# Splitting the merge and output projection weights on ScalarE and VectorE instead of GpSimd

**Trace summary.** How to read it: one execution, slowest core, us unless ns; L and a number is a source line. 1 busy time by engine, 2 the same in 40 slices (tenths; PEclk the granted TensorE clock), 3 DMA queues, 4 the chain that set the end, 5 groups by cost and what they waited for, 6 DMA issues and landing times.

```text
span 1938.4 us, 23402 instructions
## 1 busy us (share of the span) xinstructions
PE 1824.0 (94%) x8520; PEld 1496.0 (77%) x8520; DVE 1150.1 (59%) x1236; ACT 711.1 (37%) x932; POOL 627.7 (32%) x291
## 2 busy tenths in 40 slices
PE   7789989999679997999999998999999999999997
PEld 2778878888568876877888785888888888888886
DVE  2956277766541377777111317999999898534423
ACT  3620365556600015777000203544444444212202
POOL 0524477677454473553444462000000000000000
PEclk9889889999889997999999999999999999999999
DMA  7686112121124530001222251222222223732312
GB/s 268 185 304 217 49 42 66 57 62 46 38 66 151 173 76 11 1 0 44 65 75 66 79 165 49 87 87 82 91 88 76 87 76 100 247 114 60 112 41 97
DMA packets 191791, 184.24 MB, mean 95 GB/s; under 512 B 10632, under 2 KB 170992, under 8 KB 189424
## 3 DMA queue, kind: packets, MB, share of 16 engines
q1 hardware_dynamic: 178176, 163.98, 26.1%
q10 hardware_dynamic: 13552, 19.40, 3.4%
HBM read 142.99 MB, written 35.13 MB: 92 GB/s over the span
## 4 chain that ended last, share of the span: by engine, by line
PE 74%; DVE 14%; ACT 3%; issue 3%; DMA 3%; POOL 2%; ACTq 1%; SPq 0%; DVEq 0%; POOLq 0%
PE acc L871 16%; PE acc L872 16%; PE acc L873 16%; PE gp L871 8%; PE gp L873 8%; PE gp L872 7%; DVE pt_lo L2047 2%; DVE smax L2017 2%; PE gp L915 1%; DMA qs<-qf 1%; DVE yq L2000 1%; DVE qs L1997 1%; ACTq L1498 1%; DVE y_lo L1963 1%; PE gp L1005 1%
## 5 line engine op out<-in xcount | busy, mean ns | idle before, releaser
L871 PE MATMUL acc<-hx_hi,whi_both 128*128 128x512 f32 x704 | 277.0, 393 | 12.5 <-POOL wlo_both L710 4.7
L872 PE MATMUL acc<-hx_lo,whi_both 128*128 128x512 f32 x704 | 276.1, 392 | 0.0
L873 PE MATMUL acc<-hx_hi,wlo_both 128*128 128x512 f32 x704 | 275.5, 391 | 0.0
L708 POOL TENSOR_TENSOR whi_both<-wst,ones 128x1024 fp32r<-128x1024 f32 x66 | 180.0, 2728 | 281.8 <-PE acc L873 255.6
L710 POOL TENSOR_TENSOR wlo_both<-wst,whi_both 128x1024 fp32r<-128x1024 f32 x66 | 193.8, 2936 | 5.2
L871 PEld LDWEIGHTS acc<-hx_hi,whi_both 128*128 128x128 f32 x704 | 133.4, 189 | 41.6 <-POOL wlo_both L710 5.4
L873 PEld LDWEIGHTS acc<-hx_hi,wlo_both 128*128 128x128 f32 x704 | 133.4, 189 | 28.3
L872 PEld LDWEIGHTS acc<-hx_lo,whi_both 128*128 128x128 f32 x704 | 133.5, 190 | 26.8
L871 PE MATMUL acc<-y_hi,whi_both 128*128 128x512 f32 x256 | 101.1, 395 | 25.5 <-DVE y_lo L1963 25.5
L871 PE MATMUL acc<-T_hi,fac_hi 128*128 128x512 f32 x264 | 102.8, 389 | 0.3 <-DVE fac_lo L2198 0.3
L873 PE MATMUL acc<-T_hi,fac_lo 128*128 128x512 f32 x264 | 102.7, 389 | 0.0
(11 more groups left out here) (322 smaller groups left out, 4611.8 us busy)
## 6 DMA issues: line engine op xcount, KB each, us to landing
wst<-in_w_in SPq DMA_DIRECT2D x52, 512.0 KB, 4.0
wrest<-in_w_mod SPq DMA_DIRECT2D x8, 2048.0 KB, 10.5
wst<-in_w_up SPq DMA_DIRECT2D x26, 512.0 KB, 4.5
ffn_row_scratch<-ca SPq DMA_DIRECT2D x24, 512.0 KB, 2.6
wst<-in_w_down SPq DMA_DIRECT2D x32, 384.0 KB, 3.4
g_in<-ffn_row_scratch SPq DMA_DIRECT2D x24, 512.0 KB, 6.8
wup<-in_w_up SPq DMA_DIRECT2D x22, 512.0 KB, 4.9
wmod<-in_w_mod SPq DMA_DIRECT2D x8, 1024.0 KB, 13.4
```

Of the source, the lines that this page charges most:

```text
L708: nc.gpsimd.tensor_tensor(whi[s][:, 0:kc, :], wst[s][:, 0:kc, :], ones_of(kc), mult).then_inc(S["w_hi"], 1)
L871: mm(out_ap, w_h, x_h, start=first, stop=False)
L872: mm(out_ap, w_h, x_l, start=False, stop=False)
L873: return mm(out_ap, w_l, x_h, start=False, stop=last)
```

**Old kernel.**

- median of 3 runs: 1939.41 us (1929.91 to 1940.6)
- profiled execution: 1940.24 us, span 1938.4 us
- TensorE busy: 1824.0 us, 94%
- VectorE busy: 1150.1 us, 59%
- ScalarE busy: 711.1 us, 37%
- GpSimd busy: 627.7 us, 32%
- mean granted TensorE clock: 0.971
- `whi` copies on GpSimd: 66, 180.0 us, mean 2.73 us
- `wlo` differences on GpSimd: 66 (and 12 more on another line), 193.8 us, mean 2.94 us
- TensorE, 965 to 1040 us (merge): busy 75.00 of 75.00 us
- TensorE, 1087 to 1101 us (start of the output projection): busy 10.26 of 14.00 us

**Reference program.**

```python
y = jax.nn.sigmoid(g_rnn) * (y_rnn @ w_o_rnn) + jax.nn.sigmoid(g_attn) * (y_attn @ w_o_attn)
x = x + g1 * (y @ w_out)
hx2 = modulate(rms_norm(x, norm2_w), sh2, sc2)      # then the feed-forward
```

**Patch.** The sixteen weights from the second merge step to the second output weight, the remaining output weights and the first two up-projection weights are no longer split by GpSimd: ScalarE makes `whi` and VectorE `wlo`, at given places in their programs. GpSimd keeps the additions of squares. The load of the second output weight is issued ahead of the wait for the merge's end.

```diff
@@ the load queue
             for m in range(KC):
-                load_w(col(w_out, 0, m), W_S5 + m)
+                if m != 1:
+                    load_w(col(w_out, 0, m), W_S5 + m)
                 if m == 0:
+                    load_w(col(w_out, 0, 1), W_S5 + 1)
                     sp.wait_ge(S["merged"], KC)
@@ GpSimd
-            with pool.Fori(0, KC) as i:
-                split_w(W_S4 + 2, last_use=A_S4, per=2, i=i)
-                split_w(W_S4 + 3, last_use=A_S4 + 1, per=2, i=i)
...
-            for m in range(KC):
-                if m < KC - 2:
-                    split_w(W_S5 + m + 2, last_use=A_S5 + m)
-                else:
-                    split_w(W_S6 + m - (KC - 2), last_use=A_S5 + m)
-                if m < KC - 1:
-                    add_square(m)
+            for m in range(KC - 1):
+                add_square(m)
@@ ScalarE
+            def high_weight(n0, a0, per=0, i=0):
+
+                wait(act, w_loaded[n0 % 2], 16 * (n0 // 2 + 1) + 16 * (per // 2) * i)
+                full(act, a0, per, i)
+                act_of(whi[n0 % 2][:, :, :], wst[n0 % 2][:, :, :], ACT.Copy).then_inc(S["w_hi"], 1)
+
+            def branch_weights(m, s, i):
+                high_weight(W_S4 + 2 * s + 2, A_S4 + 2 * s, 4, i)
+                high_weight(W_S4 + 2 * s + 3, A_S4 + 2 * s + 1, 4, i)
+
             for s in range(2):
                 merge_gate(A_S4, s, s, None)
+                branch_weights(s, s, 0)
             with act.Fori(1, KC // 2) as i:
                 for s in range(2):
                     merge_gate(A_S4, 2 * i + s, s, (S["merged"], 2 * i + s - 1))
+                    branch_weights(2 * i + s, s, i)

             full(act, A_S4 + 14)
             for c in range(KC):
...
             for m in range(KC - 1):
+                high_weight(W_S5 + m + 2, A_S5 + m)
                 slot_read(act, A_S5 + m)
                 if m:
                     act.wait_ge(S["ssx_done"], m)
                 act_of(sqb[:, :], yq[:, m, :], ACT.Square).then_inc(S["sqx_done"], 1)
+            high_weight(W_S6 + 1, A_S5 + KC - 1)
             act.wait_ge(S["ssx_done"], KC - 1)
@@ VectorE
+            def low_weight(n0, per=0, i=0):
+
+                wait(dve, S["w_hi"], n0 + 1 + per * i)
+                v.tensor_tensor(wlo[n0 % 2][:, :, :], wst[n0 % 2][:, :, :], whi[n0 % 2][:, :, :], sub).then_inc(S["w_ready"], 1)
+
             dve.wait_ge(S["z_lo_s"], KC)
             for s in range(2):
+                low_weight(W_S4 + 2 * s + 2)
                 merge(s, s)
+                low_weight(W_S4 + 2 * s + 3)
             with dve.Fori(1, KC // 2 - 1) as i:
                 for s in range(2):
+                    low_weight(W_S4 + 2 * s + 2, 4, i)
                     merge(2 * i + s, s, i)
+                    low_weight(W_S4 + 2 * s + 3, 4, i)
+            low_weight(W_S4 + 2 * KC - 2)
             merge(KC - 2, 0, KC // 2 - 1)
+            low_weight(W_S4 + 2 * KC - 1)
+            low_weight(W_S4 + 2 * KC)

             for c in range(KC - 1):
                 low(hx_lo, yq, hx_hi, "mg_hi", "mg_lo", c)
             merge(KC - 1, 1, KC // 2 - 1)
             low(hx_lo, yq, hx_hi, "mg_hi", "mg_lo", KC - 1)
+            low_weight(W_S4 + 2 * KC + 1)
             dve.wait_ge(S["mg_lo"], KC)
             for m in range(KC):
                 slot, last = (A_S5 + m) % 2, m == KC - 1
                 dve.wait_ge(xr_loaded[m % 2], 16 * (m // 2 + 1))
+                if not last:
+                    low_weight(W_S5 + m + 2)
...
+            low_weight(W_S6 + 1)
             link(v.tensor_tensor(sh_diff[:, :], rest[:, 1, KQ:], rest[:, 1, 0:KQ], sub))
```

**Predicted.** TensorE was taken to bound both stages touched, with their ends deciding. 6.7 us at the hand-over, 1.0 at the second norm and about 1 for the clock gave 8.7 us, so 1948 us, range 1940 to 1954.

**After the run.** Run time went up by 0.57%.

| | before | after |
|---|---|---|
| median of 15 runs each (lowest to highest) | 1937.15 us (1928.4 to 1940.6, and one of 4675.6) | 1947.54 us (1938.48 to 1949.72) |
| ratio, with its 95% interval | 1 | 1.0057 (1.0041 to 1.0073) |
| span of the profiled execution | 1938.4 us | 1945.8 us |
| GpSimd busy, instructions | 627.7 us, 291 | 503.4 us, 243 |
| TensorE, first to last product of the merge (start of its first matmul to start of its last) | 911.18 to 1085.17: 173.99 us | 909.46 to 1083.44: 173.98 us |

The kernel became slower by about 11 us (0.57% of 1937), between 8 and 14 by the interval, which reaches to both sides of half a per cent. In the two traces the difference is 7.4 us, because the profiled execution of after came to the merge 1.72 us sooner (909.46 against 911.18), ahead of everything that was changed.

What follows compares the result with a forecast made beforehand.

Steps and rivals of the forecast that it cites:

- nothing would be won inside the merge: Merge loop: each product takes about 10.9 us and the next weight's split is ready well before, so moving splits shortens no wait.
- the copy of the second output weight on ScalarE's queue: Hand-over to output projection: chunk copies start near 1086.6 instead of 1075.6; second output product near 1107.2, 6.7 us lost.
- The sum: Whole kernel: 6.7 us at the hand-over, 1.0 at the second norm and about 1 for the clock, 8.7 us.
- the last chunk: Hand-over: seven low parts end near 1096.1; the last merge, its copy and low part end near 1100.9.
- the rest of the first half product: Hand-over: TensorE then needs the stretch from 1092.17 to 1098.6 in the kernel before, about 6.3 us.
- the removed pause: Hand-over: TensorE's 1.89 us pause for the late-loaded second output weight, which the earlier load removes.
- "about 1" us down for TensorE's clock: Hand-over: a TensorE starved for 15 us may lose clock for a moment, up to 2 us; about 1 in the sum.
- At the second norm it added 1.0 us: Second norm: a weight copy goes ahead of the last squares on ScalarE, on the path, adding about 1.0 us.
- the half per cent within which the likeliest outcome had been put: Whole kernel: chance 0.50 of a time within half a per cent, against 0.06 faster and 0.44 slower.
- the way to the other side: Hand-over: chunk copies keep their overlap with the last product, both pauses vanish, kernel ends at 1936 us; faster had chance 0.06.
- both pauses: Hand-over, TensorE before the change: 1.86 us for the last low part and 1.89 us for the second output weight.

**Why the prediction was right.**

- That nothing would be won inside the merge, because a weight's split was ready well before it was needed, held: the merge took 173.99 us before and 173.98 us after.
- That the copy of the second output weight on ScalarE's queue, which has to wait for the merge's last product, would take away the overlap of that product with the copies of seven merged chunks to their high parts held, and it is the main cause. TensorE reached the second output product 23.87 us after the merge's last matmul instead of 15.30, 8.57 us later. With that one order turned round and all else as changed, this stretch fell from 23.87 to 11.79 us and the kernel from 1947.54 to 1934.45 us. With nothing changed in the kernel before but the wait of the chunk copies, which now lasted until that product's end, the stretch rose by 8.08 us to 23.38 and the kernel took 1945.12 us, against 1937.28.
- The sum came close, its terms less so: in the traces they come to 9.3 us (8.30 + 2.15 - 1.89 + 0.74) where 8.7 was forecast. The prediction had the last chunk 8.7 us later; it was 8.30, as the seven low parts took 8.04 us and not 8.5. It took the rest of the first half product as 6.3 us, where the trace of before has 6.41. It took the removed pause as 1.89 us, which held. It put "about 1" us down for TensorE's clock, with a TensorE that starves for 15 us. TensorE did not starve that long: it ran each chunk as it came, with pauses of 3.44 and 3.77 us, and the 27 matmuls after the second pause took 8.56 us instead of 6.41, at a granted clock of 0.71. That is the mis-sized term, 2.15 us.
- At the second norm it added 1.0 us for a weight copy; the trace shows 0.74, as the copy began while VectorE still added the residual.
- That 1948 us was forecast and 1947.54 measured is in part luck. The forecast was a rise of 8.7 us on 1939.41, the median of the first three runs; measured was a rise of 10.4 us on 1937.15, the median of 15. The two differences nearly cancel. For the same reason the measured 0.57% (0.41 to 0.73) lies just beyond the half per cent within which the likeliest outcome had been put. The terms of the traces leave about 1 us of the 10.4 unexplained, which is inside the interval of 8 to 14 us.

The prediction also named the way to the other side: if the copies kept their overlap, both pauses would vanish and the kernel would end at 1936 us. With the seven chunk copies ahead of the weight copy and all else as changed, one pause of 0.38 us was left, the stretch to the second output product took 11.79 us, 3.51 less than before, and the kernel 1934.45 us. What the prediction did not see is that the early load needs GpSimd out of the way: with the second output weight loaded early and GpSimd still splitting every weight, the stretch took 18.19 us in the one trace taken, because the split that could now start sooner ran beside VectorE's chunk work. Moving VectorE's last merge ahead of the seven low parts, behind which it waits in every kernel here, was not tried.

On the clock, the 27 matmuls that followed the pause of 3.77 us in the changed kernel started about 0.43 us apart at first and, from 1103.89 on, 0.23 us apart. The Trainium skill ("TensorE: Matmul & The Clock Gate", Part 1) gives two levels, 1.2 GHz and 2.4 GHz, and start-to-start times of 512-column matmuls of 426.7 ns at the lower. This trace agrees with that, at 0.43 us.

**What to carry to other kernels.**

An instruction that is itself off the critical path still holds up what stands behind it on its engine: before moving work to a faster engine, look at what it waits for there and what has been running in that gap. Here the copy waited 8.91 us for a buffer, and the work behind it could have filled that time. Put work that waits for the end of a product behind work whose inputs are ready, and look for the loss where one stage hands over to the next, not in the steady loop.

**What the runs showed of the hardware.**

VectorE's `yq = sg + t1` on 128x1024 values, with both inputs in SBUF, took 2.15 to 2.31 us whenever GpSimd was splitting a weight beside it and 1.23 us when it was not; `sg = acc * sg`, with one input in PSUM, took 1.21 to 1.23 us either way. GpSimd's difference `wst - whi` lengthened at the same time, from 2.40 to 3.2 us. The Trainium skill ("SBUF — State Buffer", "Who interferes with whom") says that a VectorE instruction with two SBUF inputs contends with a GpSimd instruction that reads SBUF, and one with at most one SBUF input outside the two-port modes does not. These traces agree, with the numbers above. For this kernel it means that a transfer which starts sooner can slow the critical engine: the early load by itself let GpSimd run beside the chunk work and lengthened the low part `yq - hx_hi` beside it from 1.21 to 3.41 us. The longer times look like a wait and not like slower work: that low part ended 1.1 us after the GpSimd copy that had begun before it (1083.77 + 2.75, then 1087.60), and so did a slowed sum in the kernel before after its GpSimd copy (1063.98 + 2.41, then 1067.47).
